# Attention phase of an eight-core decoder trunk: other places for cache units, norm sums and PSUM banks

## The chip, the cores and the metric

The kernel runs on the 8 cores of one Trainium2 chip. Each core works on its own part of the batch, with the same weights; there is no exchange between cores. The metric is the device time of the slowest core in microseconds (us).

## The reference

A trunk of four layers serves 8 prompts of 2048 tokens and 128 single new tokens. Core c has prompt c and 16 of the new tokens, so each matrix of activations has 2048 + 16 columns. Cut to what matters:

```python
for i in range(4):
    h = rms_norm(x, norm_mix_g[i])
    x = x + mixer(h)          # even: pooling + spatial gating; odd: short gated convolution
    k, v = memory_kv(mem_prompt, ...)          # 256 memory tokens, new for the prompts
    x = x + cross_attend(rms_norm(x, norm_xattn_g[i]), k, v, w_q[i], w_o[i])
    # the 128 new tokens attend into cache_mem_k[i], cache_mem_v[i] instead
y = rms_norm(x, norm_final_g)

def cross_attend(h, k, v, w_q, w_o):           # 4 heads of 256
    s = einsum(h @ w_q, k) * 256 ** -0.5
    return einsum(softmax(s), v) @ w_o
```

## The kernel before

Activations lie transposed: `XP` (float32, the residual stream) and `H` (bf16, the normed input) hold 1024 features as 8 slices of 128 partitions, with the tokens as columns. The tokens are cut into five blocks (`BLK`): 0, 1 and 2 are 512 wide, 3 is 256, 4 is 256 + 16 (the new tokens). The kernel is one program for each engine, written out by hand in a fixed order; a table of semaphore values (`T`) is filled by a dry pass over all five programs. So the order of work on an engine is the order of the code, and a wait holds up all that stands behind it.

**TensorE (`pe_program`).** `group` makes one output of 128 features x one block: 8 matmuls into one PSUM bank (line 348). `next_bank` goes round banks 0 to 5 (`ring`); before a bank is written, `open_bank` waits for the instruction that read it last (`free`). Bank 6 is for the cache units, bank 7 for the norm sums.

The output projection that ends a mixer (`out_proj_blocks`) goes block by block in the order `MIX` = 0, 4, 1, 2, 3, eight groups each. After every second group two slices of the residual stream are final. DVE adds each group to `XP` (`residual`, line 922), ACT squares two slices at a time (`square`, line 705), and TensorE adds up the squares over the partitions with a matrix of ones (`norm_pair`, two matmuls, line 328). When the fourth pair is in, ACT makes 1/sqrt by Ln and Exp (`norm_rs`, lines 717 and 720), and DVE writes the normed block into `H` in eight pieces (`h_chunk`, line 909), two of which stand ahead of the residuals of groups 4 to 7 of the following block. So that TensorE doesn't wait for ACT, a pair of squares is only noted in `pend`, and `step`, called once a group, issues its sum when a number of groups have passed: 3, or 4 where the block of the pair is narrow, or what the caller gives as `behind`.

**Attention (`attention`).** Before it the weights are absorbed: `absorb_q` (16 outputs in banks of the ring, copied by ACT and DVE in turn) makes `WQK` from the keys and `w_q`; `absorb_o` makes `VWO` from the values and `w_o`. Then 16 steps t = 0 to 15, a tile of 128 tokens each:

- scores of tile t, in the bank pair 0, 1 or 2, 3 in turn (line 559);
- for t < 4 one head of `absorb_o`, four outputs in the banks `(other, other + 1, 4, 5)`; ACT copies the first two of them, DVE the last two (line 1195);
- the transpose of p, the softmax of tile t - 1, in bank 4 (line 568);
- the cache units of step t (below);
- from t = 5 two outputs of the projection of an earlier block (`o_proj`, line 582).

DVE takes the row maxima (line 1201) and scales p (line 1213), ACT does the exponentials (line 843) and copies the transposed p into `H` (line 683). After the steps the rest of block 2, then blocks 3 and 4 (256 columns each) are projected.

**Cache units.** The 16 new tokens of a core attend into a cache of 256 memory tokens each. A layer has 32 units of 512 KB in bf16, as TensorE reads them (`ck` 0 to 15, keys; `cv` 16 to 31, values). Unit k takes 8 small matmuls (lines 601 and 605) into bank 6. There are four buffers; POOL issues the DMA of unit k when unit k - 4 has been read. POOL's one queue carries all weights too. In a layer its order is: units 0 to 3, four units of `w_q` (transposed), units 4 to 7, four units of `w_o`, units 8 to 31. Units 0 to 3 are used in the last two blocks of the mixer's output projection, 4 to 7 behind the four heads of `absorb_q`, 8 and up in the steps, as `cache_units(t)` says.

Of the kernel before, what the change touches and what calls it, by code (L numbers as in the profile page):

```python
# [26 lines left out]
GROUPS = (3, 2, 1, 0)  # L27
NC = 4
HALO = 16


class Tally:
# [66 lines left out]
def build_program():  # L99
# [27 lines left out]
    with ExitStack() as st:  # L127
# [110 lines left out]

        def cache_units(t):

            if t < 4:
                return (8 + t,)
            if t < 6:
                return (12 + 2 * (t - 4), 13 + 2 * (t - 4))
            if t < 8:
                return ()
            return (16 + 2 * (t - 8), 17 + 2 * (t - 8))

        def pair_bank(ti):
            return 2 * (ti % 2)  # L250
# [26 lines left out]
        def pe_program(pe):  # L277
# [5 lines left out]
            pend = []  # L283
# [46 lines left out]
                mm.then_inc(*T.sig("pe_done", "norm sum", n, b, p))  # L330
                free[7] = ("norm ln", n, b)

            def step(behind=None):

                count[0] += 1
                while pend and pend[0][0] + (behind or (3 if BLK[pend[0][1][1]][1] == 512 else 4)) <= count[0]:
                    norm_pair(*pend.pop(0)[1])

            def flush():
# [3 lines left out]
            def group(key, w, c0, src, b, by, nk=8):  # L343
                n = BLK[b][1]
                wv = loaded(w)
                k = next_bank(*key)
                for kc in range(nk):
                    mm = pe.matmul(PSA[:, k, 0:n], lhsT=wv[:, kc, c0:c0 + 128], rhs=src[:, kc], start=(kc == 0), stop=(kc == nk - 1))  # L348
                mm.then_inc(*T.sig("pe_done", *key))
                free[k] = by  # L350
                step()

            def h_block(b):
                return H[:, :, cols(b)]
# [168 lines left out]
            def absorb_q(i, h, w):  # L523
                q.wait_ge(*T.at("kt", i, 3))
                wv = loaded(w)
                for jp in range(4):
                    k = next_bank("wqk", i, h, jp)
                    for jj in range(2):
                        for c in range(2):
                            mm = pe.matmul(PSA[:, k, jj * 256:(jj + 1) * 256], lhsT=wv[:, c, (2 * jp + jj) * 128:(2 * jp + jj + 1) * 128],  # L530
                                           rhs=KT[:, 2 * h + c, :], start=(c == 0), stop=(c == 1))
                    mm.then_inc(*T.sig("pe_done", "wqk", i, h, jp))
                    free[k] = ("wqk copy", i, h, jp)
                    step()

            def absorb_o(i, h, w, banks):
                q.wait_ge(*T.at("vt", i, 3))
                wv = loaded(w)
                for u in range(4):
                    mt, half = u // 2, u % 2  # L540
                    k = next_bank("vwo", i, h, u, bank=banks[u])
                    for c in range(2):
                        mm = pe.matmul(PSA[:, k, :], lhsT=VT[:, 2 * h + c, mt * 128:(mt + 1) * 128],
                                       rhs=wv[:, c, half * 512:(half + 1) * 512], start=(c == 0), stop=(c == 1))
                    mm.then_inc(*T.sig("pe_done", "vwo", i, h, u))
                    free[k] = ("vwo copy", i, h, u)

            def scores(i, ti):
                b, k = block_of(ti), pair_bank(ti)
# [2 lines left out]
                for half in range(2):  # L552
# [7 lines left out]
                                       rhs=WQK[:, kc, half * 512:(half + 1) * 512], start=(kc == 0), stop=(kc == 7))  # L560
                    free[k + half] = ("exp", i, ti)
                mm.then_inc(*T.sig("pe_done", "scores", i, ti))

            def p_transpose(i, ti, bank):
                q.wait_ge(*T.at("p dve", i, ti))
# [3 lines left out]
                mm.then_inc(*T.sig("pe_done", "p transpose", i, ti))  # L569
                free[k] = ("pt", i, ti)  # L570

            def o_proj(i, b, fc, bank=None, behind=None):
                n = 2 * i + 2
                if fc == 0:
                    q.wait_ge(*T.at("pt", i, tiles(b)[-1]))
# [7 lines left out]
                                   start=(kc == 0), stop=(kc == 7))  # L583
                mm.then_inc(*T.sig("pe_done", "o out", i, fc, b))
                free[k] = ("res", "o out", i, fc, b)
                step(behind)
                if fc % 2:
                    pend.append((count[0], (n, b, fc // 2)))

# [39 lines left out]
            def attention(i):  # L629
# [6 lines left out]
                for t in range(16):  # L636
                    other = 2 - pair_bank(t)
                    scores(i, t)
                    outs = out_tiles(t)
                    if t < 4:  # L640
                        absorb_o(i, t, wo[t], (other, other + 1, 4, 5))
                    if outs:
                        o_proj(i, *outs[0], bank=other, behind=1)
                    if t:
                        p_transpose(i, t - 1, 4)
                    if t == 7:
                        sample_transpose(i, "sp", bank=other + 1)
                    for k in cache_units(t):
                        cache(i, k)
                    if outs:  # L650
                        o_proj(i, *outs[1], bank=5, behind=1)
                o_proj(i, 2, 6, bank=0, behind=1)
                o_proj(i, 2, 7, bank=5, behind=1)
                p_transpose(i, 15, 4)
                sample_transpose(i, "so", bank=1)
                ring[0] = 2
                for fc in range(8):
                    o_proj(i, 3, fc, behind=3)
                sample_out(i, wo)
                for u in wo:  # L660
                    release(u)
# [13 lines left out]
        def act_program(act):  # L675
# [176 lines left out]
            def attention(i):  # L852
                n = 2 * i + 2
                for h in range(4):
                    wqk_copy(i, h, 0)
                    wqk_copy(i, h, 2)
                    if h == 1:
                        norm_rs(2 * i + 1, 3)
                for t in range(16):
                    if t < 4:  # L860
                        vwo_copy(i, t, 0)
# [5 lines left out]
                            *T.sig("act_done", "s exp", i))  # L867
                    if t:
                        pt_copy(i, t - 1)
                    if t in (9, 13):  # L870
                        norm_rs(n, (t - 9) // 4)
                    if t >= 5:
# [723 lines left out]
```

## Time and profile before

| | |
|---|---|
| median of 3 runs | 2845.46 us (2842.24 to 2846.49) |
| profiled execution | 2847.53 us |
| its span on the slowest core, core 1 | 2846.0 us |
| spans of the other cores | 2823.5 to 2839.0 us |
| TensorE matmul busy | 2701.4 us (95%) |
| TensorE weight loads busy | 1547.6 us (54%) |
| VectorE (DVE) busy | 1642.6 us (58%) |
| ScalarE (ACT) busy | 902.1 us (32%) |
| GpSimd (POOL) busy | 199.0 us (7%) |
| chain that ended last, by engine | PE 81%, DVE 7%, DMA 6%, ACT 3%, issue 3% |

The profile is of one execution. Busy time of an engine is the sum of its instructions on the slowest core. Matmuls are pipelined and their ends are modelled, so neighbouring rows can overlap by some 0.15 us. The chain is followed back from the last instruction, at each step to what released it. TensorE's granted clock is given as a share of 2.4 GHz; 0.5 is its lower level, 1.2 GHz.

### The profile page before, as it was taken

How to read it: one execution, taken by the hardware profiler on the slowest of the kernel's cores; microseconds unless marked ns; L12 is line 12 of the kernel's file. 1: busy time of each engine (PE TensorE's matmuls, PEld its weight loads, DVE VectorE, ACT ScalarE, POOL GpSimd, SP SyncE). 2: the span in 40 equal slices, each digit the busy share in tenths (PEclk: the TensorE clock that was granted, in tenths of full speed). 3: DMA queues.
4: the chain of work that ended last, by engine and by line, in shares of the span. 5: the costliest groups of instructions: out<-in, count | busy, mean ns of one | idle time of the engine just before them, and what ended most of it. 6: DMA issues, size and time to landing. Idle time of an engine off the chain costs nothing.

```text
span 2846.0 us, 47894 instructions; the slowest of 8 cores (2823.5 to 2846.0 us)
## 1 busy us (share of the span) xinstructions
PE 2701.4 (95%) x17296; PEld 1547.6 (54%) x17296; DVE 1642.6 (58%) x3223; ACT 902.1 (32%) x1848; POOL 199.0 (7%) x367
## 2 busy tenths in 40 slices
PE   5899999899999999998999998998999999999898
PEld 3655555445555555553486555554465555555444
DVE  3644775556655455564564348665665555556556
ACT  3410233454222032334442102334433212323354
POOL 0000001110000000010100000010100000000100
PEclk9999999999999999999999999999999999999999
DMA  8323246874222322297722122476613230334956
GB/s 202 61 57 54 41 74 97 140 122 76 42 42 46 67 41 42 41 113 138 119 73 53 31 34 51 85 126 117 119 44 68 56 56 16 63 61 60 140 96 165
DMA packets 84645, 222.51 MB, mean 78 GB/s; under 512 B 19296, under 2 KB 29664, under 8 KB 84224
## 3 DMA queue, kind: packets, MB, share of 16 engines
q0 software_dynamic: 50688, 181.43, 39.2%
q1 hardware_dynamic: 33728, 38.03, 5.2%
q8 instruction: 144, 2.36, 0.3%
q14 instruction: 85, 0.70, 0.1%
HBM read 381.20 MB, written 21.73 MB: 142 GB/s over the span
## 4 chain that ended last, share of the span: by engine, by line
PE 81%; DVE 7%; DMA 6%; ACT 3%; issue 3%; DVEq 0%; POOL 0%; ACTq 0%; SPq 0%; POOLq 0%
PE PSA L348 59%; PE PSA L559 7%; PE PSA L582 6%; PE PSA L413 3%; DMA SCR<-ck 3%; PE PSA L328 2%; PE PSA L400 1%; DVE H L909 1%; DVE SCR L1025 1%; DMA SCR<-cv 1%; DMA WB<-w_in_c 1%; PE PSA L568 1%; DMA XP<-x 1%; DVE NM L1201 1%; ACT SQF L705 1%
## 5 line engine op out<-in xcount | busy, mean ns | idle before, releaser
L348 PE MATMUL PSA<-H,WB 128*128 128x512 bf16 (+2 forms) x7680 | 1357.0, 339 | 14.0 <-DVE SCR L983 6.9
L348 PEld LDWEIGHTS PSA<-H,WB 128*128 128x128 bf16 x7680 | 752.8, 98 | 610.0 <-issue 22.3
L348 PE MATMUL PSA<-YA,WB 128*128 128x512 bf16 (+2 forms) x2560 | 461.9, 338 | 0.0
L922 DVE TENSOR_TENSOR XP<-PSA,XP 128x512 f32<-128x512 f32 (+2 forms) x480 | 280.3, 586 | 262.5 <-PE PSA L348 219.2
L683 ACT ACTIVATE SCR<-PSA 128x512 f32<-128x512 f32 (+5 forms) x320 | 164.6, 514 | 641.2 <-PE PSA L348 629.6
L348 PEld LDWEIGHTS PSA<-YA,WB 128*128 128x128 bf16 x2560 | 249.0, 98 | 196.6 <-issue 3.5
L683 ACT ACTIVATE YA<-PSA 128x512 bf16<-128x512 f32 (+1 forms) x304 | 159.3, 531 | 400.2 <-PE PSA L348 295.9
L1158 DVE SCALAR_TENSOR_TENSOR SCR<-SCR,GV 128x512 f32<-128x512 f32 (+1 forms) x320 | 206.1, 644 | 101.0 <-ACT SCR L683 83.9
L705 ACT ACTIVATE SQF<-XP 128x1024 bf16<-128x1024 f32 (+3 forms) x192 | 158.5, 843 | 285.9 <-DVE XP L922 217.5
L582 PE MATMUL PSA<-H,YA 128*128 128x512 bf16 (+1 forms) x1280 | 242.9, 337 | 2.8 <-ACT H L683 2.8
L559 PE MATMUL PSA<-YA,H 128*128 128x512 bf16 x1024 | 240.3, 389 | 1.2 <-DVE YA L1189 0.6
L909 DVE SCALAR_TENSOR_TENSOR H<-XP,GV,RS 128x512 bf16<-128x512 f32 (+3 forms) x344 | 195.2, 614 | 18.0 <-ACT RS L720 18.0
L1137 DVE TENSOR_TENSOR SCR<-PSA,SCR 128x512 f32<-128x512 f32 (+2 forms) x160 | 94.1, 588 | 187.5 <-PE PSA L348 186.8
L683 ACT ACTIVATE SCR<-SCR,GV 128x512 f32<-128x512 f32 (+1 forms) x160 | 101.8, 636 | 265.1 <-DVE SCR L1137 265.1
L582 PEld LDWEIGHTS PSA<-H,YA 128*128 128x128 bf16 x1280 | 120.8, 98 | 98.8 <-issue 13.0
L559 PEld LDWEIGHTS PSA<-YA,H 128*128 128x128 bf16 x1024 | 99.9, 100 | 129.4 <-issue 19.6
L843 ACT ACTIVATE KV<-PSA,NM 128x256 f32<-128x256 f32 x256 | 118.0, 476 | 134.0 <-DVE NM L1201 134.0
L1201 DVE TENSOR_REDUCE NM<-PSA 128x4 f32<-128x1024 f32 x64 | 78.4, 1224 | 139.6 <-PE PSA L559 139.6
L413 PE MATMUL PSA<-WB,H 128*128 128x256 bf16 (+1 forms) x1088 | 134.0, 284 | 26.1 <-DMA WB<-w_in_ab 11.9
L1025 DVE TENSOR_TENSOR SCR<-SCR 128x527 f32<-128x527 f32 (+5 forms) x200 | 119.5, 598 | 47.1 <-ACT SCR L683 29.4
L413 PEld LDWEIGHTS PSA<-WB,H 128*128 128x128 bf16 (+1 forms) x1088 | 108.1, 101 | 46.7 <-issue 29.8
L328 PE MATMUL PSA<-SQF,onesb 128*128 128x512 bf16 (+3 forms) x392 | 93.8, 331 | 36.3 <-ACT SQF L705 36.3
(106 smaller groups left out, 1684.8 us busy)
## 6 DMA issues: line engine op xcount, KB each, us to landing
SCR<-ck POOLq DMA_DIRECT2D x64, 512.0 KB, 17.4
SCR<-cv POOLq DMA_DIRECT2D x64, 512.0 KB, 8.9
WB<-w_in_c POOLq DMA_DIRECT2D x64, 512.0 KB, 11.3
WB<-w_in_ab POOLq DMA_DIRECT2D x40, 512.0 KB, 11.0
WB<-w_out_ab POOLq DMA_DIRECT2D x16, 512.0 KB, 9.0
WB<-w_k POOLq DMA_DIRECT2D x16, 512.0 KB, 7.3
WB<-w_v POOLq DMA_DIRECT2D x16, 512.0 KB, 9.3
WB<-w_q POOLq DMA_DIRECT2D x16, 512.0 KB, 15.9
```

The costliest lines, as they stand in the source:

```text
L328: mm = pe.matmul(PSA[:, 7, 0:width], lhsT=onesb[:], rhs=squares(n, b, p)[:, c, :], start=(p == 0 and c == 0), stop=(p == 3 and c == 1))
L348: mm = pe.matmul(PSA[:, k, 0:n], lhsT=wv[:, kc, c0:c0 + 128], rhs=src[:, kc], start=(kc == 0), stop=(kc == nk - 1))
L413: mm = pe.matmul(PSA[0:m, k + qd // 2, (qd % 2) * 256:(qd % 2) * 256 + 256], lhsT=H[:, kc, t0:t0 + m], rhs=wv[:, kc, :], start=(kc == 0), ...
L559: mm = pe.matmul(PSA[:, k + half, :], lhsT=H[:, kc, ti * 128:(ti + 1) * 128], rhs=WQK[:, kc, half * 512:(half + 1) * 512], start=(kc == 0) ...
L582: mm = pe.matmul(PSA[:, k, 0:width], lhsT=VWO[:, kc, fc * 128:(fc + 1) * 128], rhs=H[:, kc, t0:t0 + width], start=(kc == 0), stop=(kc == 7))
L683: act.activation(out=out, in_=src, func=func, scale=scale).then_inc(*T.sig("act_done", *done))
L705: act.activation(out=squares(n, b, p), in_=src, func=AF.Square).then_inc(*T.sig("act_done", "square", n, b, p))
L843: act.activation(out=E32[:, h * 256:(h + 1) * 256], in_=PSA[:, k + h // 2, (h % 2) * 256:(h % 2) * 256 + 256], func=AF.Exp, bias=NM[:, ti ...
L909: dve.scalar_tensor_tensor(out=out, in0=XP[:, kc, t0:t0 + width], scalar=gcol(gain_base(n) + kc), in1=RS[:, T.rs.get((n, b), 0), 0:width], ...
L922: dve.tensor_tensor(out=XP[:, fc, t0:t0 + width], in0=PSA[:, k, 0:width], in1=XP[:, fc, t0:t0 + width], op=ALU.add).then_inc(*T.sig("dve_d ...
L1025: dve.tensor_tensor(out=nxt[:, lo:HALO + n], in0=cur[:, lo:HALO + n], in1=cur[:, lo - sh:HALO + n - sh], op=ALU.add).then_inc(*T.sig("dve_ ...
L1158: dve.scalar_tensor_tensor(out=cv[:, 0:m], in0=cx[:, r:r + m], scalar=gcol(cw + 16 * r), in1=cv[:, 0:m], op0=ALU.mult, op1=ALU.add).then_i ...
```

## The change

- `cache_units`: steps 0 and 1 have none; steps 2 to 5 have two each (8, 9; 10, 11; 12, 13; 14, 15). Before, steps 0 to 3 had one each and steps 4 and 5 two. From step 8 nothing changes.
- `step` counts the columns that TensorE streams, not groups: a sum is issued when `BEHIND` = 12000 columns have passed since its pair was noted. A 512-wide group counts 4096, a group of block 3 2048, of block 4 2176, an output of `absorb_q` or `absorb_o` 1024, the scores of a tile 8192, an output of `o_proj` 4096 or 2048.
- `absorb_o` writes its third and fourth output into banks 5 and 4 (before: 4 and 5). In steps 1 to 4 the transpose of p goes into bank 5 (before: 4) and stands behind the cache units of the step.
- The projection of block 3 uses the banks 2, 3, 0, 5, 2, 3, 4, 1 (before the ring from bank 2: 2, 3, 4, 5, 0, 1, 2, 3).
- On ACT, `norm_rs` of block 3 ahead of attention moves from the copies of `absorb_q` to step 1, behind the copy of p.

```diff
+BEHIND = 12000
...
         def cache_units(t):
 
-            if t < 4:
-                return (8 + t,)
-            if t < 6:
-                return (12 + 2 * (t - 4), 13 + 2 * (t - 4))
-            if t < 8:
+            if t < 2 or t in (6, 7):
                 return ()
-            return (16 + 2 * (t - 8), 17 + 2 * (t - 8))
+            return (2 * t + 4, 2 * t + 5) if t < 6 else (2 * t, 2 * t + 1)
...
-            def step(behind=None):
-
-                count[0] += 1
-                while pend and pend[0][0] + (behind or (3 if BLK[pend[0][1][1]][1] == 512 else 4)) <= count[0]:
+            def step(columns):
+
+                count[0] += columns
+                while pend and pend[0][0] + BEHIND <= count[0]:
                     norm_pair(*pend.pop(0)[1])
...
-                step()
+                step(nk * n)
...
-                    step()
+                    step(1024)
...
                     free[k] = ("vwo copy", i, h, u)
+                    step(1024)
...
                 mm.then_inc(*T.sig("pe_done", "scores", i, ti))
+                count[0] += 8192
...
-                step(behind)
+                step(8 * width)
...
                     if t < 4:
-                        absorb_o(i, t, wo[t], (other, other + 1, 4, 5))
+                        absorb_o(i, t, wo[t], (other, other + 1, 5, 4))
                     if outs:
-                        o_proj(i, *outs[0], bank=other, behind=1)
-                    if t:
+                        o_proj(i, *outs[0], bank=other)
+                    if outs and t:
                         p_transpose(i, t - 1, 4)
                     if t == 7:
                         sample_transpose(i, "sp", bank=other + 1)
                     for k in cache_units(t):
                         cache(i, k)
+                    if t and not outs:
+                        p_transpose(i, t - 1, 5)
                     if outs:
-                        o_proj(i, *outs[1], bank=5, behind=1)
-                o_proj(i, 2, 6, bank=0, behind=1)
-                o_proj(i, 2, 7, bank=5, behind=1)
+                        o_proj(i, *outs[1], bank=5)
+                o_proj(i, 2, 6, bank=0)
+                o_proj(i, 2, 7, bank=5)
                 p_transpose(i, 15, 4)
                 sample_transpose(i, "so", bank=1)
+                for fc, k in enumerate((2, 3, 0, 5, 2, 3, 4, 1)):
+                    o_proj(i, 3, fc, bank=k)
                 ring[0] = 2
-                for fc in range(8):
-                    o_proj(i, 3, fc, behind=3)
...
                     wqk_copy(i, h, 2)
-                    if h == 1:
-                        norm_rs(2 * i + 1, 3)
...
                         pt_copy(i, t - 1)
+                    if t == 1:
+                        norm_rs(2 * i + 1, 3)
```

## Rows read from the trace of the kernel before

**Rows 1.** Cores: span and mean granted TensorE clock.

```profile
core 1: 2846.0 us, clock 0.986
core 2: 2839.0 us, clock 0.989
```

**Rows 2.** Waits of TensorE, core 1, whole span: us in total, times, longest.

```profile
PE PSA L328 <- ACT SQF L705: 36.3, 23, 8.2
PE PSA L601 <- DMA SCR<-ck: 32.8, 6, 9.4
...
PE PSA L568 <- DVE YA L1195: 6.2, 12, 0.5
```

**Rows 3.** Timeline of TensorE, layer 1, steps 0, 1, 6: start, us, what [idle before].

```profile
1290.89 3.63 PE L559 MATMUL PSA<-YA,H 128*128 128x512 bf16 x16
...
1305.69 0.61 PE L601 MATMUL PSA<-SCR,PADS 128*16 128x256 bf16 x8 [9.45 <-DMA SCR<-ck]
1306.23 6.19 PE L559 MATMUL PSA<-YA,H 128*128 128x512 bf16 x16
...
1314.66 0.61 PE L568 MATMUL PSA<-ident,EO 128*128 128x128 bf16 x8 [0.51 <-DVE YA L1195]
...
1341.58 3.62 PE L559 MATMUL PSA<-YA,H 128*128 128x512 bf16 x16
```

**Rows 4.** Timeline of POOL, layer 1: the issues of units 9, 11, 12.

```profile
1285.55 0.53 POOL L1358 DMA_DIRECT2D SCR<-ck  x1 [1.64 <-PE PSA L530]
...
1291.51 0.53 POOL L1358 DMA_DIRECT2D SCR<-ck  x1 [2.81 <-PE PSA L601]
1306.85 0.53 POOL L1358 DMA_DIRECT2D SCR<-ck  x1 [14.81 <-PE PSA L601]
```

**Rows 5.** DMA issues, a window around each of these three: KB, us to landing.

```profile
SCR<-ck POOLq DMA_DIRECT2D x1, 512.0 KB, 23.5
...
SCR<-ck POOLq DMA_DIRECT2D x1, 512.0 KB, 23.2
...
SCR<-ck POOLq DMA_DIRECT2D x1, 512.0 KB, 10.3
```

**Rows 6.** Timeline of TensorE, layer 1, block 4 of the output projection.

```profile
1229.30 2.94 PE L348 MATMUL PSA<-YA,WB 128*128 128x272 bf16 x24
1232.99 0.39 PE L328 MATMUL PSA<-SQF,onesb 128*128 128x272 bf16 x2 [0.75 <-ACT SQF L705]
```

**Rows 7.** Timeline of ACT, the same stretch.

```profile
1229.60 1.28 ACT L717 ACT_TABLE_LOAD   x1 [1.77 <-PE PSA L328]
```

**Rows 8.** Timeline of DVE, the same stretch: first `h_chunk` pair, last residual.

```profile
1232.40 1.42 DVE L909 SCALAR_TENSOR_TENSOR H<-XP,GV,RS 128x512 bf16<-128x512 f32 x2 [1.47 <-ACT RS L720]
...
1238.75 1.64 DVE L922 TENSOR_TENSOR XP<-PSA,XP 128x272 f32<-128x272 f32 x3
```

**Rows 9.** Timeline of TensorE, layer 0: output projection, then end of attention.

```profile
457.49 0.59 PE L328 MATMUL PSA<-SQF,onesb 128*128 128x512 bf16 x2 [1.30 <-ACT SQF L705]
...
513.93 0.59 PE L328 MATMUL PSA<-SQF,onesb 128*128 128x512 bf16 x2
...
523.72 0.38 PE L328 MATMUL PSA<-SQF,onesb 128*128 128x256 bf16 x2 [1.99 <-ACT SQF L705]
...
665.01 0.59 PE L328 MATMUL PSA<-SQF,onesb 128*128 128x512 bf16 x2 [0.37 <-ACT SQF L705]
...
670.34 1.03 PE L582 MATMUL PSA<-H,YA 128*128 128x256 bf16 x8 [0.70 <-ACT H L683]
```

**Rows 10.** Timeline of DVE, layer 0, block 3 of the output projection.

```profile
516.14 1.41 DVE L909 SCALAR_TENSOR_TENSOR H<-XP,GV,RS 128x512 bf16<-128x512 f32 x2 [0.20 <-ACT RS L720]
...
522.43 0.42 DVE L922 TENSOR_TENSOR XP<-PSA,XP 128x256 f32<-128x256 f32 x1
```

**Rows 11.** Windows, layer 2: busy us of PE, PEld, DVE, ACT, POOL, granted clock, DMA.

```profile
1919.00:1923.00 4.00, 4.00 (x34) 2.49 (x27) 0.97 (x2) 1.86 (x5) 0.53 (x1) 0.57 1.09 169
```

**Rows 12.** Waits of TensorE, core 2, whole span.

```profile
PE PSA L601 <- DMA SCR<-ck: 30.4, 5, 9.0
```

More of the change, by code:

```diff
@@ L570, in p_transpose, with o_proj @@
                 free[k] = ("pt", i, ti)
-            def o_proj(i, b, fc, bank=None, behind=None):
+            def o_proj(i, b, fc, bank=None):
                 n = 2 * i + 2
```

## Prediction

> **What bounds the kernel now.** I read the cores first [rows 1]: core 1 ends last with 2846.0 us, at a mean granted clock of 0.986, and core 2 is 7 us shorter. The page gives TensorE 95% of the span of core 1 as busy, and the chain that ended last runs for 81% of it over TensorE. So TensorE is the bound, and only what makes it idle or slow counts. The second view was therefore the list of waits, TensorE alone [rows 2]. Two of its largest rows belong to the places that the diff touches: 32.8 us for cache units (`ck`), 36.3 us for squares of the norm (most of that at the start of the program, but 8.0 us of it at one place that comes once in each layer). The third view was TensorE's timeline through one attention phase, and the timelines of DVE, ACT and POOL beside it. All numbers below are of core 1.
>
> **The cache units.** In step 0 of attention the kernel streams scores and the first `absorb_o`, then wants unit 8. In layer 1 it stands idle for 9.45 us [rows 3]. Why it is late is seen on POOL: units 9 and 11 are issued at 1285.6 and 1291.5 us, but land 23 us later [rows 4, 5], and unit 8 just before them does the same, since eight earlier transfers (four of `w_o`, `ck` 4 to 7) are still in front of them on one queue. Unit 9 lands at 1285.55 + 23.5 = 1309.1, unit 11 at 1291.51 + 23.2 = 1314.7, unit 12 at 1306.85 + 10.3 = 1317.2. The new plan asks for 8 and 9 in step 2, for 10 and 11 in step 3, 12 and 13 in step 4, 14 and 15 in step 5. Will they be there? A step of scores and `absorb_o` takes 5.2 us (16 matmuls from 1290.89, and 1.73 us behind them), a pair of units 0.55, a transpose of p 0.5. Scores of step 0 would start at about 1293.5 in layer 1 (below), so step 2 reaches unit 9 at 1293.5 + 3 x 5.2 + 1.2 = 1310.3 (landed 1309.1), step 3 reaches unit 11 at 1316.5 (1314.7), step 4 unit 13 at 1321.1 and step 5 unit 15 at 1327.9. Units 13 and 15 come behind 12 in the queue; units 9 to 12 landed 2.4 to 3 us apart, so they are due by 1320 and 1326. The margins are thin (1 to 2 us), but all positive, in the layer where the wait is longest. In the other layers the wait was 6.9, 6.0 and 9.0 us. I take the whole 32.8 us as gained; the other bound, the queue again the limit, is a rival below.
>
> Behind that wait the matmuls are slow: scores of step 1 take 6.19 us, scores of step 0 3.63 [rows 3]. Over the four layers these excesses, with those of the eight small matmuls of unit 8, are 1.4, 2.8, 2.1 and 2.7 us: 9.0 us. They go with the idle stretch that causes them. Bound from below 0, if other waits keep the clock low; I take 9.0.
>
> **The transposes.** Before, p's transpose of steps 1 to 3 asks for bank 4 straight after `absorb_o` wrote it, and waits 0.5 us each time for DVE's copy: 6.2 us in 12 waits [rows 2, 3]. Now it stands on bank 5, which is the bank that DVE copies first, so the wait is no shorter by that; but in steps 2 and 3 two cache units (0.55 us) stand in between and cover it. Step 1 has no unit and keeps its 0.5. Gain 8 x 0.51 = 4.1 us (0 to 6.2).
>
> **The norm sums.** A sum was placed a number of groups after its squares were asked for (1 in attention, 3, or 4 behind narrow blocks); now it comes 12000 columns later. For 512-wide blocks that is the same 3 groups, and in the attention steps it is also the same place (8192 of scores and 4096 of one projection). It differs at four places.
>
> 1) The last sum of block 0, which was placed after group 2 of the 272-wide block 4, moves to behind group 5: 3 x 0.93 = 2.8 us later (the 24 matmuls from 1229.30 [rows 6]). ACT's table load, Ln, Exp and the first square of block 4 stand behind this sum [rows 7], and DVE's eight `h_chunk` too, each pair of which stands ahead of a residual [rows 8]. All of these move 2.8 us back. So the first square of block 4 is ready at 1232.99 + 2.8 = 1235.8, and TensorE arrives, two groups later than the sum, at 1229.30 + 2.8 + 1.9 = 1234.0: it waits 1.8. The last residual of block 4 (1238.75 before, the first of three in its row) comes at 1241.5, its square ends at 1242.8, and TensorE, with the sum now after group 2 of the next block, arrives at 1235.8 + 3 x 1.73 + 3 x 0.22 = 1241.6: it waits 1.2. Together 4 x 3.0 = 12.1 us of loss. In exchange go the waits that stood there, 0.75 [rows 6] and 0.5 to 0.8 for the first square of block 1 (ACT is free earlier): 5.7 us in four layers.
>
> 2) In the even layers the first sum of block 0 no longer falls into the last map, where it waited 1.30 us [rows 9], but after group 4: gain 2 x 1.3 = 2.6.
>
> 3) The last sum of block 2 moves from behind group 2 of block 3 (256 wide) to behind group 5, 2.6 us. DVE's chain of four pairs of `h_chunk` and residuals started at 516.14 and reached the last residual at 522.43 [rows 10]; now that residual comes at 525.1. The wait of 1.99 us of the sum at 523.72 [rows 9] goes, as that sum is moved behind the third head of `absorb_q`: gain 4 x 2.0 = 8.0. But `absorb_q` goes round the same six banks as the groups of block 3. Its third, fourth, fifth and sixth writes need the residuals of groups 4 to 7 out of the way, that is DVE at 520.5, 522.2, 523.8 and 525.5, and the seventh needs ACT's first copy, behind the last square, at about 526.7. TensorE waits there 1.2 + 0.7 + 1.2 + 0.75, and 0.45 ahead of it for the first square of block 3: 4.3 us a layer, 17.2 in all. (Between 2 a layer, if the older waits only change their name, and 6, if they add without overlap; 4.3 is worked through from the rows.) So this part loses as much as it gains, and more.
>
> Behind the old wait of 2.0 the clock fell in two of the four layers: in 1919 to 1923 the granted clock was 0.57 [rows 11], and 16 matmuls of `absorb_q` took 3.55 us where they usually take 1.92. With layer 3 that was 2.9 us. I count it as gained, since the new waits are shorter each; that it returns is a rival. The Trainium skill ("TensorE: Matmul & The Clock Gate", Part 1) says that the clock is gated to half after idleness and opened again by activity, and it speaks for the first gain and against the second: the new waits are five in about 9 us. By that rule the 2.9 us would not be gained, and as much or more added in the other layers; the trace agrees with the rule where it fell, but two layers with the same wait kept 1.00.
>
> 4) At the end of attention two sums move behind the first two and six narrow projections, and the banks are other ones. The 0.37 us wait for a square and the 0.70 us wait of group 2 for ACT's copy of p [rows 9] go, as that bank is now used by group 6. DVE's `h_chunk` of block 2 starts 0.9 later, and the banks of its residuals are free in time by my count. Gain 1.07 in the first three layers, 3.2 us. In the last layer DVE's chain of residual and `h_chunk` ends the program, and its start hangs on a sum that is not earlier than before: 0 (between -1 and +1).
>
> **Sum.** Gains 32.8 + 9.0 + 4.1 + 5.7 + 2.6 + 8.0 + 2.9 + 3.2 = 68.3, losses 12.1 + 17.2 = 29.3, net 39.0 us. Core 1 goes from 2846.0 to 2807.0. Core 2 had 30.4 us of the first wait [rows 12] and less of its slow matmuls, so gains about 34 and ends near 2805; core 1 stays last. The profiled execution took 2847.5 us, 1.5 above its span and 2.1 above the median of the runs shown, so the median of 2845.5 should go to 2806.5.
>
> **Rivals.**
> - *The queue stays the limit.* Units 8 to 15 are wanted within four steps; if they land 3.5 us apart, or the cores that now run more closely together slow each other's transfers, TensorE waits in steps 3 to 5 instead. For: the margins of 1 to 2 us. Against: units landed 2.4 to 3 us apart. The least that stays gained is one step without a unit, about 5 us a layer: 20 us less, 2826.
> - *The late sums cost more: the clock falls in them.* Eight places (block 4 and `absorb_q`, four layers) at about 1.6 us, as in layer 2: 13 us more, 2819. For: it fell in two of four layers at 2.0 us. Against: single waits of 0.8 to 1.8 are not shown to do it.
> - *The late sums cost nothing*, because DVE catches up and the banks are free: then 15 to 20 us of the 29.3 are not lost, 2789.
> - *Slower than before.* The same mechanism without recovery: after the wait of block 4 the clock stays at its lower level on the way to scores of step 0. TensorE's work there is 55 us a layer, and each us of it costs one more at half the clock. From 10 us a layer the gain is gone; at 12 it is 2855. The low stretches of rows 3 and 11 ended within some 6 us of work, so there is little for it.
> - *It does nothing*: the wait for unit 8 becomes one of the same length for unit 9. Unit 9 landed only 3.4 us after unit 8, two steps are 10; nothing speaks for it. 2845.
>
> **How the numbers follow.** Forecast (2797 to 2816) 0.64; queue 0.14; clock in the late sums 0.10; nothing lost 0.08; slower 0.02; nothing done 0.02. The likeliest gives 2806.5. The range runs from 2794 to 2822: it takes in the forecast with its bounds, the second rival whole, half of the first and part of the third. About 0.2% (6 us) is what a measurement of this kernel can tell from no change: faster than that 0.95, within it 0.02, slower 0.03.
>
> **What would show it.** In the changed profile: no TensorE wait above 2 us for `ck`, with scores of step 1 at 3.6 us and not 5 to 6; scores of step 6 in layer 1 about 37 us after those of step 0, where the rows of before have 1341.6 - 1290.9 = 50.7 [rows 3]; p's transpose waiting 0.5 us in step 1 alone; a wait of about 1.8 for ACT's squares late in block 4 and of 1.2 after group 2 of block 1; the waits of `absorb_q` (`PE PSA L530` before) on DVE's residuals, new, about 3 us a layer; no wait ahead of the third narrow projection. I am wrong if waits for `ck` of several us stand in steps 3 to 5, if waits of `absorb_q` are absent, or if the granted clock is low in block 4 or `absorb_q` in most layers.

## The result, and the profile after

The median went from 2845.46 us to 2811.4 us (2809.1 at the least): 0.9875 of the time before, 95% interval 0.9861 to 0.9889, or 34 us less where 39 were forecast. The profiled execution took 2810.99 us with a span of 2809.4. All comparisons are of executions in which no die ran at a lowered clock. The first rows are the cores of the kernel after (span, mean granted clock), to be read against [rows 1].

```profile
core 1: 2809.4 us, clock 0.993
core 2: 2793.9 us, clock 0.992
```

The waits of TensorE on core 1 over the whole span (us in total, times, longest) answer to [rows 2].

```profile
PE PSA L325 <- ACT SQF L706: 36.7, 19, 10.5
...
PE PSA L527 <- DVE XP L923: 9.8, 12, 1.1
...
PE PSA L527 <- ACT YA L684: 2.4, 4, 0.6
PE PSA L600 <- DMA SCR<-ck: 2.4, 3, 1.0
PE PSA L567 <- DVE YA L1196: 2.0, 4, 0.5
```

The 32.8 us for cache units are 2.4. The 6.2 us of p's transpose are 2.0, four waits of 0.5. New are the two rows of `absorb_q` (L527), 12.2 us together. The row of squares kept its size, but its waits stand elsewhere; without the three at the start of the program they are 16, and were 20.

**The steps.** TensorE's timeline in layer 1, core 1, answers to [rows 3] (start, us, what, idle before).

```profile
1286.79 3.63 PE L557 MATMUL PSA<-YA,H 128*128 128x512 bf16 x16
...
1291.97 3.62 PE L557 MATMUL PSA<-YA,H 128*128 128x512 bf16 x16
...
1297.83 0.61 PE L567 MATMUL PSA<-ident,EO 128*128 128x128 bf16 x8 [0.51 <-DVE YA L1196]
...
1303.55 0.61 PE L600 MATMUL PSA<-SCR,PADS 128*16 128x256 bf16 x16
...
1315.84 0.40 PE L600 MATMUL PSA<-SCR,PADS 128*16 128x256 bf16 x8 [1.03 <-DMA SCR<-ck]
...
1324.63 1.67 PE L557 MATMUL PSA<-YA,H 128*128 128x512 bf16 x7
```

Scores of steps 0 and 1 both take 3.6 us: nothing slow is left behind the old idle stretch. Units 8 and 9 (one row of 16 matmuls, at 1303.55) need no wait; only unit 13 in step 4 is late, by 1.03 us. From scores of step 0 to those of step 6 it is 37.8 us, and was 50.7.

**The output projection.** Blocks 4 and 1 in layer 1, beside [rows 6], whose 0.75 is gone. The sum at 1228.23 is the first of block 4, that at 1235.32 its last.

```profile
1224.10 0.59 PE L325 MATMUL PSA<-SQF,onesb 128*128 128x512 bf16 x2
...
1228.23 0.39 PE L325 MATMUL PSA<-SQF,onesb 128*128 128x272 bf16 x2 [1.68 <-ACT SQF L706]
...
1235.32 0.39 PE L325 MATMUL PSA<-SQF,onesb 128*128 128x272 bf16 x2 [1.05 <-ACT SQF L706]
```

**`absorb_q`** in the same layer. Its first waits are short and come close together.

```profile
1268.85 0.59 PE L325 MATMUL PSA<-SQF,onesb 128*128 128x512 bf16 x2
...
1271.62 0.38 PE L325 MATMUL PSA<-SQF,onesb 128*128 128x256 bf16 x2 [0.43 <-ACT SQF L706]
...
1274.62 0.60 PE L527 MATMUL PSA<-KV,WB 128*128 128x256 bf16 x4 [0.87 <-DVE XP L923]
...
1276.27 0.60 PE L527 MATMUL PSA<-KV,WB 128*128 128x256 bf16 x4 [0.52 <-DVE XP L923]
1277.93 0.60 PE L527 MATMUL PSA<-KV,WB 128*128 128x256 bf16 x4 [1.06 <-DVE XP L923]
1279.14 1.51 PE L527 MATMUL PSA<-KV,WB 128*128 128x256 bf16 x8 [0.61 <-ACT YA L684]
...
1281.54 2.59 PE L527 MATMUL PSA<-KV,WB 128*128 128x256 bf16 x16
```

The releaser is DVE's residual, held back by the `h_chunk` pairs that now start later. DVE's timeline there, to be read against [rows 10]:

```profile
1271.06 1.42 DVE L910 SCALAR_TENSOR_TENSOR H<-XP,GV,RS 128x512 bf16<-128x512 f32 x2 [3.26 <-ACT RS L721]
1272.39 0.42 DVE L923 TENSOR_TENSOR XP<-PSA,XP 128x256 f32<-128x256 f32 x1
1272.73 1.41 DVE L910 SCALAR_TENSOR_TENSOR H<-XP,GV,RS 128x512 bf16<-128x512 f32 x2
...
1277.36 0.42 DVE L923 TENSOR_TENSOR XP<-PSA,XP 128x256 f32<-128x256 f32 x1
```

DVE works without a gap from 1271.06 until the last residual at 1277.36, and was idle for 3.26 us before, waiting for the norm. The clock fell behind these waits. Windows of layer 1 (us, busy us of PE, PEld, DVE, ACT, POOL, then the granted clock):

```profile
1272.00:1276.00 4.00, 2.89 (x35) 1.76 (x34) 4.00 (x8) 0.63 (x2) 2.65 (x5) 1.00 1.04 172
1276.00:1280.00 4.00, 2.06 (x14) 1.36 (x15) 3.58 (x7) 2.12 (x5) 0.54 (x1) 0.94 1.02 167
1280.00:1284.00 4.00, 4.00 (x31) 2.51 (x29) 1.32 (x2) 1.30 (x3) 0.53 (x1) 0.63 1.07 176
```

In the last of them it was mostly at 1.2 GHz. A row of 16 matmuls took 2.59 us (the one at 1281.54) where layer 0 has 1.92 with the same waits and no fall. The stage from `sample q` (the query of the new tokens, in the output projection) to scores of step 0 tells how often that was: it takes 40.7 us or 42.0 in the even layers, 40.0 or 41.4 and more in the odd ones, and the longer time stands in 12 of 24 layers of six cores. The kernel before has such a fall there too, in 15 of its 24 layers, each time behind its one wait of 2.0 us: in layer 0, for instance, the stage took 38.6 us on core 1 without it, and 40.2 or 40.3 with it on the other five.

### The profile page after: what moved, and what is told of

The parts are those of the page before. It is cut to its first block, busy times and chain, and to the rows that moved or that the text cites. A ratio compares the mean times of both kernels' runs of the same rounds, so it can differ in the third digit from the quotient of the medians.

```text
span 2809.4 us, 47886 instructions; the slowest of 8 cores (2793.9 to 2809.4 us)
## 1 busy us (share of the span) xinstructions
PE 2689.1 (96%) x17296; PEld 1544.1 (55%) x17296; DVE 1640.7 (58%) x3223; ACT 905.2 (32%) x1848; POOL 198.0 (7%) x367
## 4 chain that ended last, share of the span: by engine, by line
PE 84%; DVE 6%; DMA 5%; ACT 2%; issue 2%; DVEq 0%; SPq 0%; POOL 0%; ACTq 0%; POOLq 0%
PE PSA L345 61%; PE PSA L581 7%; PE PSA L557 7%; PE PSA L410 3%; PE PSA L325 2%; DVE H L910 2%; DMA SCR<-ck 2%; DVE SCR L1026 2%; DMA WB<-w_in_c 1%; PE PSA L397 1%; DMA XP<-x 1%; PE PSA L567 1%; PE PSA L527 1%; PE PSA L604 1%; ACT SCR L762 1%
## 5 line engine op out<-in xcount | busy, mean ns | idle before, releaser
L557 PE MATMUL PSA<-YA,H 128*128 128x512 bf16 x1024 | 232.1, 379 | 1.9 <-DVE YA L1190 1.2
L410 PEld LDWEIGHTS PSA<-WB,H 128*128 128x128 bf16 (+1 forms) x1088 | 107.0, 100 | 46.5 <-issue 30.4
L325 PE MATMUL PSA<-SQF,onesb 128*128 128x512 bf16 (+3 forms) x392 | 94.0, 332 | 36.7 <-ACT SQF L706 36.7
```

The lines of the kernel that those rows point to most:

```text
L325: mm = pe.matmul(PSA[:, 7, 0:width], lhsT=onesb[:], rhs=squares(n, b, p)[:, c, :], start=(p == 0 and c == 0), stop=(p == 3 and c == 1))
L410: mm = pe.matmul(PSA[0:m, k + qd // 2, (qd % 2) * 256:(qd % 2) * 256 + 256], lhsT=H[:, kc, t0:t0 + m], rhs=wv[:, kc, :], start=(kc == 0), ...
L557: mm = pe.matmul(PSA[:, k + half, :], lhsT=H[:, kc, ti * 128:(ti + 1) * 128], rhs=WQK[:, kc, half * 512:(half + 1) * 512], start=(kc == 0) ...
```

## The experiments

Each comparison is with the kernel before on the same chip. The runs came on three chips: the first four kernels on one (before: 2850.2 us), the next four on a second (2859.5), the last four on a third (2843.6); the first two rows of the table are the profiles of the result above. The times in us are medians. The table gives TensorE's stages in the profiled execution, in us, as means over the six cores whose records of the scores are complete; "odd" are layers 1 and 3. The waits for `ck` and the spans are means over all eight cores.

| kernel | ratio to before | q to scores 0, even / odd | scores 0 to 6, even / odd | `ck` waits | span |
|---|---|---|---|---|---|
| before | 1 | 39.5 / 39.7 | 43.9 / 49.4 | 27.3 | 2834.3 |
| changed | 0.9875 | 41.0 / 41.3 | 36.7 / 38.2 | 3.7 | 2801.7 |
| e1_units | 0.9885 | 39.5 / 42.8 | 38.2 / 39.6 | 8.5 | 2809.2 |
| e2_sums | 0.9994 | 40.8 / 41.7 | 43.1 / 49.7 | 28.0 | 2839.8 |
| e3_banks | 0.9950 | 40.0 / 41.9 | 41.2 / 48.9 | 31.3 | 2827.7 |
| e4_units_banks | 0.9872 | 39.6 / 41.9 | 36.9 / 40.2 | 10.4 | 2802.4 |
| after_again | 0.9865 | 41.5 / 42.8 | 36.7 / 40.3 | 11.1 | 2810.0 |
| e5_chunks | 0.9835 | 37.1 / 43.0 | 38.0 / 40.2 | 14.7 | 2804.1 |
| e6_groups_chunks | 0.9861 | 36.5 / 44.1 | 37.8 / 40.1 | 16.6 | 2800.0 |
| e7_units_early | 0.9914 | 41.3 / 42.8 | 38.6 / 46.2 | 25.7 | 2823.9 |
| e8_short_wqt | 0.9813 | 37.1 / 36.4 | 37.7 / 37.7 | 0.6 | 2783.0 |
| e9_behind_8000 | 0.9840 | 38.3 / 38.2 | 36.8 / 39.1 | 4.7 | 2792.8 |
| e5_again | 0.9839 | 37.1 / 38.1 | 37.7 / 39.0 | 6.0 | 2789.7 |
| e6_again | 0.9830 | 36.5 / 39.1 | 37.6 / 39.9 | 9.9 | 2786.6 |

**e1_units: the cache units alone**, on the kernel before.

```diff
-            if t < 4:
-                return (8 + t,)
...
+            if t < 2 or t in (6, 7):
                 return ()
+            return (2 * t + 4, 2 * t + 5) if t < 6 else (2 * t, 2 * t + 1)
```

> The kernel before with the new cache_units alone. Theory (the parts add up as in the prediction's sum): the waits for ck (32.8 us on core 1) and the slow matmuls behind them (9.0) go, nothing else moves: about 40 us faster, ratio 0.986; no wait for ck above 1.1 us. Rival (most of the gain comes with the sums and banks, or the queue is the limit once the steps are not slowed by other waits): 20 us or less, ratio 0.993 or more, with waits for ck in steps 3 to 5.

Measured: 2819.6 us, 0.9885 with a 95% interval of [0.9868, 0.9901], as in all that follows. Waits of TensorE on its slowest core:

```profile
PE PSA L597 <- DMA SCR<-ck: 8.5, 10, 1.6
...
PE PSA L564 <- DVE YA L1191: 6.2, 12, 0.5
```

This part alone carries nearly the whole gain, though it is 31 to 33 us and not the 40 expected, and single waits for `ck` reach 1.6 us. The waits of the transpose stay at 6.2 without the new bank and order.

**e2_sums: the sums placed by columns alone** (with `norm_rs` in step 1).

```diff
-            def step(behind=None):
+            def step(columns):
-                count[0] += 1
-                while pend and pend[0][0] + (behind or (3 if BLK[pend[0][1][1]][1] == 512 else 4)) <= count[0]:
+                count[0] += columns
+                while pend and pend[0][0] + BEHIND <= count[0]:
```

> The kernel before with the norm sums by columns alone (and norm_rs of block 3 at step 1, which they need). Theory: the new waits (4 x 3.0 in blocks 4 and 1, 4 x 4.3 around absorb_q) outweigh the ones removed (5.7 + 2.6 + 8.0 + 2.9), but the wait for unit 8 stands behind them and shrinks by what TensorE comes later, since the unit lands when the queue brings it: about 5 us slower to no change, ratio 1.000 to 1.002. Without that cover it would be 10 us slower (1.0035). Rival (the sums by columns are worth their place): faster by 5 us or more, ratio below 0.998.

Measured: 2850.6 us, 0.9994 [0.9983, 1.0006]. On its slowest core:

```profile
PE PSA L604 <- DMA SCR<-ck: 29.5, 4, 8.7
...
PE PSA L531 <- DVE XP L925: 9.8, 12, 1.1
...
PE PSA L531 <- ACT YA L686: 2.4, 4, 0.6
```

The rows of `absorb_q` are those of the changed kernel to the tenth: they come from this part alone. Yet the kernel is not slower, where the recorded sum has the part at 6.9 us of loss, and at 10 without the end of attention. The interval allows at most 1.7. In this kernel the wait for unit 8 still stands behind the late sums and can hide what they cost, as was expected of it; so it takes e4 below to test the price.

**e3_banks: the banks and the transpose alone.**

```diff
-                        absorb_o(i, t, wo[t], (other, other + 1, 4, 5))
+                        absorb_o(i, t, wo[t], (other, other + 1, 5, 4))
...
+                    if t and not outs:
+                        p_transpose(i, t - 1, 5)
...
+                for fc, k in enumerate((2, 3, 0, 5, 2, 3, 4, 1)):
+                    o_proj(i, 3, fc, bank=k, behind=3)
```

> The kernel before with the banks alone (absorb_o 5, 4; p's transpose of steps 1 to 4 in bank 5 behind the units; the banks of the projection of block 3). Units 8 to 11 still stand one in each of steps 0 to 3. Theory: one unit (0.33 us) covers most of the 0.5 us wait in steps 1 to 3, and the end of attention gains 0.7 (the pt copy) in three layers: 5 to 7 us faster, ratio 0.9975 to 0.998. Rival (the transposes gain nothing, as bank 5 comes free later): 2 us, ratio 0.999.

Measured: 2839.2 us, 0.9950 [0.9931, 0.9970], a larger gain than the 5 to 7 us expected: 11 us by the medians, 14 by the ratio. On its slowest core:

```profile
PE PSA L601 <- DMA SCR<-ck: 34.3, 9, 10.4
...
PE PSA L568 <- DVE YA L1197: 2.2, 12, 0.2
```

The waits for the transpose fell by the forecast 4, and stand behind a cache unit in every step here. Where the rest of the gain comes from, these rows don't tell; the stage of the steps is 2.7 us shorter than before in even layers, but on another chip.

**e4_units_banks: both, with the sums at their old places**, that is, the changed kernel without the columns.

```diff
-            def step(columns):
+            def step(behind=None):
-                count[0] += columns
-                while pend and pend[0][0] + BEHIND <= count[0]:
+                count[0] += 1
+                while pend and pend[0][0] + (behind or (3 if BLK[pend[0][1][1]][1] == 512 else 4)) <= count[0]:
```

> The changed kernel without its norm sums by columns: cache units and banks new, sums at the old places by groups. Theory: the sums by columns lose about 10 to 13 us net once the wait for unit 8 no longer hides it (29.3 lost; 19.2 of 20 gained), so this one is faster than the changed kernel: 2845 - 46 = 2799, ratio 0.9840. Rival (the sums gain as much as they lose, or gain): 2811 or more, ratio 0.9875 or above.

Measured: 2814.5 us, 0.9872 [0.9847, 0.9898]: the same as the changed kernel's 0.9875 (and 0.9865 below) within the intervals, and not the 0.9840 expected. Waits of TensorE, slowest core:

```profile
PE PSA L597 <- DMA SCR<-ck: 11.4, 13, 1.9
```

The waits of `absorb_q` are gone, as they must be, but the time is not, as far as the interval tells: its lower end leaves room for 8 us. What TensorE does sooner, it seems to wait for units in the steps: 10.4 us, where the changed kernel has 3.7, or 11.1 on its second chip. The parts don't add up either: 0.9885 and 0.9950 would make 0.9836. The errors of the two together are 0.0026, so this points the same way and proves little alone.

**after_again, e5_chunks, e6_groups_chunks, e7_units_early** ran together. The first is the changed kernel once more. e5 moves the eight `h_chunk` of block 2 from between the residuals of block 3 into steps 0 to 4, where DVE has room:

```diff
-                        if j and 3 <= fc < 7:
+                        if 0 < j < 4 and 3 <= fc < 7:
...
+                    for kc in {0: (0, 1), 1: (2, 3), 2: (4,), 3: (5,), 4: (6, 7)}.get(t, ()):
+                        h_chunk(2 * i + 1, 2, kc)
```

e6 does that to e4_units_banks (sums by groups), and counts only groups of 8 matmuls, so that those of the last map no longer count:

```diff
-                step()
+                if nk == 8:
+                    step()
```

e7 asks for the units one step earlier, two in each of steps 1 to 4:

```diff
-            if t < 2 or t in (6, 7):
+            if t < 1 or t in (5, 6, 7):
                 return ()
-            return (2 * t + 4, 2 * t + 5) if t < 6 else (2 * t, 2 * t + 1)
+            return (2 * t + 6, 2 * t + 7) if t < 5 else (2 * t, 2 * t + 1)
```

> The changed kernel itself, beside the three that follow, on the chip that they run on. All theories: ratio 0.986 to 0.989 to the kernel before, waits as in its first profile (ck about 2 to 9 us in all, absorb_q about 12).

> The changed kernel, but DVE's eight h_chunk of block 2 no longer stand ahead of the residuals of block 3: they follow in steps 0 to 4 of attention. Theory (absorb_q waits for banks because the late sum holds up the chunks, which stand ahead of the residuals): the waits of absorb_q for DVE's residuals (9.8 us in 12) and ACT's copies (2.4) go, sample q to scores of step 0 gets 3 to 4 us shorter in each layer. But the units land when the queue brings them: of these 12 to 14 us some 4 to 8 come back as waits for ck, and the time falls by 5 to 9 us. Rival (absorb_q waits for ACT's squares and copies in any order): the waits stay, no change of time.

> Units and banks as in the changed kernel, sums at the old places by groups, except that the last map no longer counts (so the first sum of block 0 waits no more in the even layers), and DVE's chunks of block 2 in steps 0 to 4. Theory: none of the waits around absorb_q is left, block 4 keeps its 0.75 and 0.5 to 0.8; TensorE would be about 15 us ahead of the changed kernel, and the queue takes back more than half of it as waits for ck: 4 to 9 us faster than the changed kernel, ck waits 10 to 16 us. Rival (the queue is not a limit): 15 us faster, ck waits below 5.

> The changed kernel with the pairs of units one step earlier (8, 9 in step 1, to 14, 15 in step 4). Theory (the queue brings a unit about every 3 us, and the margins of steps 2 to 5 are 1 to 2 us): every pair is now wanted some 5 to 6 us earlier, so TensorE waits 3 to 5 us more a layer for ck: waits for ck of 12 to 20 us, and with the slow matmuls behind longer ones the time rises by 12 to 20 us. Rival (a unit lands a fixed time after its issue, and earlier reading gives earlier issue): less than 6 us slower.

Measured: after_again 2820.0 us, 0.9865 [0.9843, 0.9887]; e5 2811.8, 0.9835 [0.9820, 0.9850]; e6 2812.1, 0.9861 [0.9818, 0.9904], with one execution of 2842.5 that makes the interval wide; e7 2832.8, 0.9914 [0.9898, 0.9931].

e5 shows the mechanism of the waits in `absorb_q`: without the chunks ahead of the residuals they are gone, and the stage is 4.4 us shorter in the even layers (41.5 to 37.1). In the odd ones it is 43.0, with 42.8 in after_again: there waits for units, 4 to 5 us a layer, take their place. On that chip the changed kernel waits 11.1 us for `ck`, e5 14.7, e6 16.6. Whether e6 is faster than the changed kernel, by the 4 to 9 us expected, its interval doesn't tell. e7 shows how thin the margin is. TensorE in layer 1, core 4:

```profile
1303.92 0.60 PE L600 MATMUL PSA<-SCR,PADS 128*16 128x256 bf16 x8 [3.98 <-DMA SCR<-ck]
1307.89 0.61 PE L600 MATMUL PSA<-SCR,PADS 128*16 128x256 bf16 x8 [3.36 <-DMA SCR<-ck]
1308.43 1.03 PE L567 MATMUL PSA<-ident,EO 128*128 128x128 bf16 x8
1309.68 4.74 PE L557 MATMUL PSA<-YA,H 128*128 128x512 bf16 x15 [0.22 <-issue]
```

One step earlier, units 8 and 9 are 4.0 and 3.4 us late, the next matmuls run slower, and the kernel is 12.8 us slower than the changed one (12 to 20 were expected), with 25.7 us of waits for `ck`. So here too the slow matmuls stand behind the idle time, and the step at which the units are asked for decides over both.

**e8_short_wqt, e9_behind_8000, e5_again, e6_again** ran together, on the third chip. e8 is e5 with 64 KB in place of 512 in each of the four `w_qt` transfers, so it leaves out most of these weights and computes something else, with the same instructions; e9 is the changed kernel with sums 8000 columns behind.

```diff
-                    yield wqt_d[i, h], 2048
+                    yield wqt_d[i, h][:, 0:256], 256
```

```diff
-BEHIND = 12000
+BEHIND = 8000
```

> As e5_chunks, but the four transfers of w_qt ahead of units 4 to 15 carry 64 KB instead of 512 KB each, so the rest of each weight slot keeps what it held and the absorbed query weights are not the reference's; all instructions are the same. Theory (the queue from sample q to unit 15 is the limit, most of all in the odd layers): some 11 us of transfers leave the queue, the waits for ck fall from about 15 us to below 3, and sample q to scores of step 6 falls to 74 to 75 us in all four layers (from 76 in the even and 83 to 84 in the odd ones): 16 to 20 us faster than e5_again. Rival (odd layers are longer there for a reason on the engines): no more than 4 us.

> The changed kernel with BEHIND = 8000. The last sums of blocks 0 and 2 then come one narrow group later than before the change, not three. Theory: the waits for squares in blocks 4 and 1 fall from 2.7 to about 1.5 us a layer and those of absorb_q from 3 to about 1.5, TensorE reaches step 0 about 2 to 3 us earlier in each layer, and the queue takes back half: 3 to 6 us faster than the changed kernel, ratio 0.984 to 0.986. Rival (8000 is two wide groups, and the squares are then not ready): new waits for ACT's squares in every wide group, slower than the changed kernel.

> e5_chunks once more, beside the others: ratio 0.982 to 0.985.

> e6_groups_chunks once more: its first interval was wide. Its cores' mean span was 4 us below that of e5_chunks: ratio 0.981 to 0.985 expected, 0 to 5 us faster than e5_again. Rival: no difference, as the queue sets the end of the phase in both.

Measured: e8 2792.4 us, 0.9813 [0.9774, 0.9851]; e9 2800.3, 0.9840 [0.9806, 0.9875]; e5_again 2799.9, 0.9839 [0.9781, 0.9898]; e6_again 2797.3, 0.9830 [0.9800, 0.9860]. So e8 is 7.5 us faster than e5_again, where 16 to 20 were expected: on this chip e5 waits 6.0 us for `ck` and not 14.7, and there was less to take away. The rival, at most 4, is out all the same.

With less data in the queue the odd layers become like the even ones: from `sample q` to scores 6 they take 74.0 us, the even ones 74.7; in e5_again they take 77.1. The waits for `ck` are 0.6 us. The DMA view for 1255 to 1310 us of core 1, around the same work in both, shows what fills that stretch: first of e5_again (queue: packets, MB, share of 16 engines; issues: KB each, us to landing)

```profile
q0 software_dynamic: 2555, 9.33, 102.9%
...
SCR<-ck POOLq DMA_DIRECT2D x9, 512.0 KB, 11.3
WB<-w_o POOLq DMA_DIRECT2D x4, 512.0 KB, 16.3
```

and of e8 (the first row is the busy share of the 16 engines, in tenths, in 40 slices):

```profile
DMA  4999999999999999999286999889999989999981
...
q0 software_dynamic: 2448, 8.91, 94.7%
...
SCR<-ck POOLq DMA_DIRECT2D x9, 512.0 KB, 9.7
WB<-w_o POOLq DMA_DIRECT2D x4, 512.0 KB, 10.9
```

In e5_again the packets of POOL's queue keep all 16 engines busy all the time. At 9.33 MB in 55 us a unit of 0.52 MB takes 3.1 us. In e8 the queue ran nearly empty once (the slices at 2 and 8 tenths), and `w_o` lands in 10.9 us for 16.3. So in the odd layers of e5_again the start of attention can be little shorter than its transfers take. The changed kernel has this row in the same window, 3.3 us a unit:

```profile
q0 software_dynamic: 2387, 8.73, 100.2%
```

The Trainium skill ("DMA: Bandwidth & Descriptors", "Issuing engines are not separate DMA queues") says that transfers run on the same 16 DMA engines whichever engine starts them. The trace agrees in that POOL's queue alone reaches 100.2% of them; no run here gave some of its transfers to another engine.

e9 takes back most of the waits in `absorb_q`. TensorE, slowest core:

```profile
PE PSA L527 <- DVE XP L923: 2.8, 4, 0.7
PE PSA L527 <- ACT YA L684: 2.4, 4, 0.6
```

The first is down from 9.8. The waits for squares in blocks 4 and 1 are not: 1.68 and 0.93 us a layer, for 1.68 and 1.05, where 1.5 in all was expected. From `sample q` to scores 0 it is 38 us, 3 less than in the changed kernel, which ran on another chip.

## Why the prediction was right, and where it was off

**The cache units.** Forecast 32.8 us of waits gone, measured 30.4 on core 1 (32.8 to 2.4). With the slow matmuls (9.0) and the transposes (4.1) the steps 0 to 6 were to gain 45.9 us over four layers. They gained 44.3: 10.1, 12.8, 9.7 and 11.6. The landmark of 37 us between scores 0 and 6 in layer 1 came out at 37.8, of which 1.03 is the one late unit. e1 shows that the units do it, e7 that the step chosen is the reason. The margins of 1 to 2 us were right, and were used up elsewhere: on the second chip the same kernel waited 11.1 us for `ck`.

**The transposes.** 4.1 us forecast, 6.2 - 2.0 = 4.2 measured, with step 1 alone left.

**The sums, blocks 4 and 1.** 1.8 + 1.2 us forecast, 1.68 + 1.05 measured, and the two old waits are gone.

**The sums, `absorb_q`.** Forecast 0.45, 1.2, 0.7, 1.2 and 0.75; measured 0.43, 0.87, 0.52, 1.06 and 0.61. That is 3.5 us a layer for 4.3: the term was over-sized by a fifth, most of it in the waits behind DVE. Its 17.2 us were 14.0 of waits and some 1.5 of slower matmuls, in one layer, on core 1. Of all layers about half lost these 1.4 to 1.5 us. The Trainium skill ("TensorE: Matmul & The Clock Gate", Part 1) puts the clock down to how busy the engine has been; the windows above agree, since the clock fell behind four waits of 0.5 to 1.1 us, none of which is long alone. But the kernel before lost as much in 15 of 24: the two of four layers that the working goes by are those of core 1. So the rival was half right in place and wrong in price, as the new falls stand where old ones stood; and the 2.9 us counted as gained were not, but for about half on core 1 (two falls before, one after) and next to nothing over the cores (15 and 12). The working also puts most of the 36.3 us of waits for squares at the start of the program; 16.9 stand there, and no term hangs on it.

**Where the sum missed.** By core 1, from one execution to the other: the steps 0 to 6 gained 44.3, steps 6 to 15 another 1.3, the end nothing (43.34 to 43.43), as forecast for the last layer. The rest, from the end of one attention to scores 0 of the next, lost 8.9 where 6.9 were forecast: 6.3, 0.2, 0.55 and 1.9. Of the first 6.3, 4.6 stood there before any code that the change touches had run. This row of the kernel after, in the first blocks, starts 2.05 us later than the same one before (132.31), and takes 2.52 us longer (before 3.61):

```profile
134.36 6.13 PE L345 MATMUL PSA<-H,WB 128*128 128x512 bf16 x16 [3.47 <-DVE SCR L984]
```

Without these 4.6 the gain on core 1 would be 41.2 for the 39.0 forecast. Over all cores the mean span went down by 32.6 us, since the others had less of the wait: 27.3 us for `ck` where core 1 had 32.8. **The step that failed is the use of one execution's core 1 as the measure of the median**, by some 5 us.

The forecast for core 2 failed too: 2805 was said, 2793.9 measured, a gain of 45 and not 34. The two cores of a pair stand 8 to 10 us apart, and which one is ahead changes from execution to execution (2800.3 and 2809.4, then 2808.0 and 2798.4 for cores 0 and 1; core 2 itself took 2793.9, 2794.7 and 2806.1). The waits for squares in the first 135 us are 14.1 us on core 2 and 20.6 on core 1, 6.5 of the 15.5 us between the two.

```profile
PE PSA L325 <- ACT SQF L706: 20.6, 3, 10.5
```

**What the working didn't see.** It added the parts, and the runs point to a sum that falls short. For units and banks it has 46 us; e4, which is these two alone, gained 36 (29 to 44 by its interval). The late sums it priced at 6.9 us net. TensorE's stages did grow by about that: in the odd layers by 1.5 us ahead of `sample q`, in all layers by 1.5 behind it. But the kernel did not: e2 shows at most 1.7 us of loss, with the wait for unit 8 as a cover, and e4, without the late sums, is no faster than the changed kernel by its ratio (the interval leaves room for 8 us). So the gain of the units was likely put too high, and the loss of the sums too; the two errors cancel, and that the forecast of 39 came as near to 34 is in part luck.

The reason that the rows give: from `sample q` to unit 15, TensorE in the odd layers is as fast as POOL's queue, with all 16 engines full. A microsecond that TensorE saves there, it waits for a unit. e8 shows it for e5 by taking bytes out of the queue. For e4 itself this stays an inference: it ran on another chip than the changed kernel, and the waits for `ck` differ by chip (3.7 and 11.1 us for the same program, one profile each). It is the mechanism of the first rival. The forecast took 2.4 to 3 us a unit, from one layer of one core, though its own rows have 3.4 between units 8 and 9; the rows above give 3.1 to 3.3.

**Open.** Why the odd layers' transfers are slower, and by other amounts on other chips, was not separated. A candidate stands in the traces: SyncE's stores of the convolution state (`ncs`, `ncp`), which only the odd layers have. In the changed kernel, core 1, 1245 to 1285 us:

```profile
q0 software_dynamic: 1366, 4.99, 86.5%
q1 hardware_dynamic: 3260, 0.14, 29.8%
```

The second row is SyncE's queue: 0.14 MB in 3260 packets takes 29.8% of the 16 engines' time, beside POOL's transfers. In the even layers the like stores end before `sample q`. It is no full answer: in e5_again cores 1, 5 and 7 have none of these packets behind `sample q` and take 38.0 to 41.0 us to scores 0, while core 3 has them and takes 36.4. Nor was it found where e3 gains more than its waits for the transpose.

**A version that beats both.** e5 (with the chunks in the steps) beats the changed kernel on one chip, 2811.8 to 2820.0 us; their intervals of the ratio, 0.9820 to 0.9850 and 0.9843 to 0.9887, just overlap, but no execution does (2808.6 to 2814.3 us, and 2817.7 to 2822.5). The lowest median of a full kernel is e6_again's 2797.3.

## What to carry to other kernels

When the work of a phase waits on one queue, move the consumers by as many microseconds as the queue is behind, and work out the landing times from the rows: the waits and the slow matmuls behind them go together. Before adding the gains of several edits in such a phase, ask whether bytes or instructions set its length; what is saved beside a full queue comes back as a wait for it. And take the sum over several cores or executions: here the program's start alone moved one core by 4.6 us.

## What the runs showed of the hardware

- The granted clock fell behind waits of 0.5 to 1.1 us that came close together, in about half of the layers (12 of 24), and each fall cost 1.4 to 1.5 us. Behind one wait of 2.0 us it fell in 15 of 24; in [rows 11] that cost 1.6 us.
- Behind idle stretches of 4.0 and 3.4 us in e7 a row of 15 score matmuls took 4.74 us for 3.4.
- A 512 KB transfer of `w_o` on POOL's queue took 16.3 us to land with the queue full, and 10.9 with 1.8 MB a layer less in it.
- SyncE's stores of the odd layers, 0.14 MB in 3260 packets, took 29.8% of the 16 DMA engines' time over 40 us, and 4.99 MB of POOL's transfers 86.5%.
- The same program waited 3.7 us for cache units on one chip and 11.1 on another, with the same order of work (one profile each).
